# Stick-breaking attention on one Trainium2 core: units of two heads and four key blocks, with score products on row halves and value products on column halves

## Chip, cores and metric

The kernel runs on one core of a Trainium2 chip. The metric is the device time of one execution in microseconds (us); less is better. A time of a kernel is the median of its runs, and the trace is that of one profiled execution.

## What is computed

One step of a hybrid decoder layer for 1024 prompt rows and 8 decode rows: an input projection, stick-breaking attention (8 heads of 64) beside a pooling path, an output projection with residual, a mixture of experts and a gated embedding. The change is in the attention of the prompt and in what is interleaved with it.

```python
def stick_breaking(q, k, v, q_pos, k_pos, bias):
    z = jnp.einsum('bqhd,bkhd->bhqk', q.astype(jnp.float32), k.astype(jnp.float32)) * SB_SCALE
    z = z + bias.astype(jnp.float32)[None, :, None, None]
    mask = k_pos[None, :] < q_pos[:, None]
    log_beta = jax.nn.log_sigmoid(z)
    log_keep = jnp.where(mask, jax.nn.log_sigmoid(-z), 0.0)
    later = lax.cumsum(log_keep, axis=3, reverse=True) - log_keep
    a = jnp.where(mask, jnp.exp(log_beta + later), 0.0)
    return jnp.einsum('bhqk,bkhd->bqhd', a, v.astype(jnp.float32)).astype(v.dtype)
...
def finish(h, attn, pool, p, w_out, ...):
    mixed = jnp.concatenate([attn.reshape(b, t, ATTN_WIDTH), pool.astype(attn.dtype)], axis=-1)
    h = h + mixed @ w_out
    m = rmsnorm(h, g_ffn).reshape(b * t, D_MODEL)
    ...
```

The sums of logarithms are computed as products: `keep` is the sigmoid of the negated score, a scan multiplies it up from the last key to the first, and `beta` times the scanned `keep` of the next key is the weight `a`.

## The kernel before

The stage begins when the input projection is done and ends when the routing of the experts begins (lines 674 to 1031). All operands of the attention lie in SBUF: `qT` and `kT` with the 64 dimensions of an even head in partitions 0 to 63 and of the odd one in 64 to 127, `v_sb` with keys in partitions.

A *turn* is one head of one query tile: `n = (t - 1) * 8 + h`, t = 1 to 8, with t key blocks of 128. For a turn TensorE computes the scores (L826, 64 rows of the array; L829 adds the causal mask to the last block) into one of two PSUM tiles `p_sc`; ScalarE takes two sigmoids (L927, L928); VectorE scans (L986) and multiplies (L988); TensorE transposes the weights block by block into `p_at` (L839); ScalarE copies them to `aT` (L938); TensorE multiplies by the values (L850), with the transposed weights as the stationary operand and 64 value columns moving. When the eight heads of a tile are done, ScalarE copies `p_o` to `attn` (L954, "attn").

Two other kinds of work are interleaved. *Decode pages*: 64 pages of 128 cached value rows, 256 KB each, are loaded by SP through a ring of four; ScalarE rounds a page to its upper half `v_hi` (L944), VectorE subtracts to get the lower half `v_lo` (L1004; together "split"), TensorE multiplies both by the decode columns (L860, L861), all into one accumulator, the second bank of `p_sc[1]`. *Pieces*: the output projection of a finished tile T is cut into eight pieces, k = 0 to 7: transposes of `attn` with a copy to `mixT` (k = 0, L883 and L960), four groups of products with `w_out` (k = 1 to 4, L899), the residual and the gain on VectorE (L1023, L1025), transposes for the router (k = 5, 6, L907, copied by L1028) and the router's products (k = 7, L912). POOL (GpSimd) stores the finished rows and loads the next ones (L803 to L810). The order of the tiles is `jobs = [1, 2, 3, 4, 0, 5, 6, 7, 8]`, tile 0 being the decode rows.

The order is written out by hand in the list `plan`; each engine walks through it and does its own part of every entry, so within an engine everything keeps the order of the plan. An iteration puts down, in this order: the transposes of turn n ("turn"), the scores of turn n + 2, two or three pages, the splits up to three pages ahead of the next page, one or two pieces, the values of turn n. There are three buffers each of `v_hi` and `v_lo`, and page p + 3 can be split once page p is multiplied.

## Time and profile before

| | us |
|---|---|
| median of 3 runs | 1676.35 |
| lowest and highest run | 1670.82, 1677.61 |
| span of the profiled execution, first to last instruction | 1654.1 |
| median less span | 22.25 |
| TensorE busy in the span | 1427.3 (86%) |
| VectorE busy | 1049.3 (63%) |
| ScalarE busy | 845.5 (51%) |
| GpSimd busy | 240.0 (15%) |

The profiled execution is given by its span; its own total, with what lies before the first and after the last instruction, is not in the profile. Each engine's busy time is a sum over its instructions. Matmuls overlap in the array and their ends are modelled, so a TensorE that is busy all the time need not run at its peak, and a rate is read from the distance between starts. Records of a float32 product come in pairs: one product of the program is two weight loads (PEld) and two matmuls (PE) in the trace. PEclk is the granted clock as a share of 2.4 GHz.

### The profile page before, as it was taken

How to read it: one execution, taken by the hardware profiler on the slowest of the kernel's cores; microseconds unless marked ns; L12 is line 12 of the kernel's file. 1: busy time of each engine (PE TensorE's matmuls, PEld its weight loads, DVE VectorE, ACT ScalarE, POOL GpSimd, SP SyncE). 2: the span in 40 equal slices, each digit the busy share in tenths (PEclk: the TensorE clock that was granted, in tenths of full speed). 3: DMA queues.
4: the chain of work that ended last, by engine and by line, in shares of the span. 5: the costliest groups of instructions: out<-in, count | busy, mean ns of one | idle time of the engine just before them, and what ended most of it. 6: DMA issues, size and time to landing. Idle time of an engine off the chain costs nothing. (4 is left out here: it accounts for less than half of the span.)

```text
span 1654.1 us, 20293 instructions
## 1 busy us (share of the span) xinstructions
PE 1427.3 (86%) x6504; PEld 1093.8 (66%) x6504; DVE 1049.3 (63%) x1248; ACT 845.5 (51%) x1129; POOL 240.0 (15%) x244
## 2 busy tenths in 40 slices
PE   6887799789999999995488888888888888874998
PEld 4775588656566666662367777777777777754887
DVE  4687521256653355343778888888888888865453
ACT  4332421255443244431167777777777777754443
POOL 0676000000000000000311211111111111110000
PEclk9999899878997799697599999999999999996999
DMA  4765511365410011103779999999988889922431
GB/s 162 217 216 179 190 45 57 113 225 168 131 45 13 26 39 39 38 26 117 281 251 329 339 332 336 341 341 336 332 330 329 328 329 330 351 111 101 160 139 64
DMA packets 136918, 324.07 MB, mean 196 GB/s; under 512 B 12882, under 2 KB 14802, under 8 KB 135697
## 3 DMA queue, kind: packets, MB, share of 16 engines
q1 hardware_dynamic: 123760, 292.17, 50.0%
q0 software_dynamic: 13104, 31.22, 5.1%
q8 instruction: 30, 0.49, 0.1%
q14 instruction: 24, 0.19, 0.0%
HBM read 304.33 MB, written 36.02 MB: 206 GB/s over the span
## 5 line engine op out<-in xcount | busy, mean ns | idle before, releaser
L1339 DVE TENSOR_TENSOR w_lo<-w_gate,w_hi 128x1024 fp32r<-128x1024 f32 x128 | 156.6, 1225 | 61.5 <-ACT w_hi L1334 51.5
L1334 ACT ACTIVATE w_hi<-w_gate 128x1024 fp32r<-128x1024 f32 x128 | 135.8, 1063 | 107.8 <-PE p_y L1356 79.7
L986 DVE TENSOR_TENSOR_SCAN keep<-keep 128x128 f32<-128x128 f32 (+7 forms) x64 | 86.9, 1358 | 163.7 <-ACT beta L928 163.7
L1339 DVE TENSOR_TENSOR w_lo<-w_down,w_hi 128x1024 fp32r<-128x1024 f32 x128 | 155.4, 1222 | 15.2 <-ACT w_hi L1334 11.1
L1339 DVE TENSOR_TENSOR w_lo<-w_up,w_hi 128x1024 fp32r<-128x1024 f32 x128 | 153.3, 1221 | 9.6 <-ACT w_hi L1334 5.2
L1334 ACT ACTIVATE w_hi<-w_up 128x1024 fp32r<-128x1024 f32 x128 | 135.9, 1061 | 31.2 <-PE p_g L1356 31.2
L1334 ACT ACTIVATE w_hi<-w_down 128x1024 fp32r<-128x1024 f32 x128 | 135.4, 1060 | 22.4 <-PE p_u L1356 18.4
L1352 PE MATMUL p_y<-w_hi,hiddenT_hi 128*128 128x512 f32 x256 | 104.1, 406 | 47.2 <-DVE hiddenT_lo L1537 47.2
L201 PE MATMUL p_z<-w_in_hi,xT_hi 128*128 128x512 f32 x288 | 119.8, 416 | 17.6 <-DVE w_in_lo L226 14.5
L938 ACT ACTIVATE aT<-p_at 128x512 f32<-128x512 f32 (+3 forms) x96 | 43.9, 490 | 143.7 <-PE p_at L839 143.3
L202 PE MATMUL p_z<-w_in_lo,xT_hi 128*128 128x512 f32 x288 | 115.7, 402 | 0.0
L203 PE MATMUL p_z<-w_in_hi,xT_lo 128*128 128x512 f32 x288 | 115.5, 401 | 0.0
L1352 PE MATMUL p_g<-w_hi,xeT_hi 128*128 128x512 f32 x256 | 100.7, 393 | 2.4 <-DVE xeT_lo L1510 2.4
L1353 PE MATMUL p_g<-w_hi,xeT_lo 128*128 128x512 f32 x256 | 100.5, 392 | 0.0
L1353 PE MATMUL p_y<-w_hi,hiddenT_lo 128*128 128x512 f32 x256 | 100.5, 392 | 0.0
L1352 PE MATMUL p_u<-w_hi,xeT_hi 128*128 128x512 f32 x256 | 99.6, 389 | 0.0
L1353 PE MATMUL p_u<-w_hi,xeT_lo 128*128 128x512 f32 x256 | 99.6, 389 | 0.0
L475 POOL TENSOR_TENSOR prod<-w_in_raw,q_bc 128x512 f32<-128x512 f32 x64 | 86.5, 1352 | 74.1 <-DMA w_in_raw<-in_cache_k 46.6
L850 PEld LDWEIGHTS p_o<-v_sb,aT 128*128 128x128 f32 x576 | 85.2, 223 | 17.9 <-issue 10.5
L826 PE MATMUL p_sc<-kT,qT 64*128 64x512 f32 (+3 forms) x192 | 92.9, 597 | 1.5 <-PEq L509 1.5
L850 PE MATMUL p_o<-v_sb,aT 128*128 128x64 f32 x576 | 85.9, 303 | 6.1 <-ACT aT L938 6.1
L1352 PEld LDWEIGHTS p_y<-w_hi,hiddenT_hi 128*128 128x128 f32 x256 | 48.4, 189 | 63.9 <-issue 44.8
(260 smaller groups left out, 3006.1 us busy)
## 6 DMA issues: line engine op xcount, KB each, us to landing
w_gate<-in_w_gate SPq DMA_DIRECT2D x32, 2048.0 KB, 9.8
w_up<-in_w_up SPq DMA_DIRECT2D x32, 2048.0 KB, 10.1
w_down<-in_w_down SPq DMA_DIRECT2D x32, 2048.0 KB, 10.6
w_in_raw<-in_cache_k SPq DMA_DIRECT2D x64, 256.0 KB, 2.9
v_page<-in_cache_v SPq DMA_DIRECT2D x64, 256.0 KB, 2.9
x<-in_x_all SPq DMA_DIRECT2D x19, 512.0 KB, 3.4
w_in_raw<-in_w_in SPq DMA_DIRECT2D x32, 256.0 KB, 3.8
y_loaded<-expert_rows SPq DMA_DIRECT2D x8, 1024.0 KB, 7.1
```

What stands on the lines that cost most here:

```text
L201: pe.matmul(p_z[n][:], x_hi[par][:, k, :], w_hi[:, k, cs], start=(k == 0), stop=False)
L202: pe.matmul(p_z[n][:], x_hi[par][:, k, :], w_lo[:, k, cs], start=False, stop=False)
L203: ins = pe.matmul(p_z[n][:], x_lo[par][:, k, :], w_hi[:, k, cs], start=False, stop=(k == KD - 1))
L475: ins = pool.tensor_tensor(out=prod[j % Q_RING][:], in0=k_pg[j % Q_RING][:], in1=q_bc[par][:], op=ALU.mult)
L826: ins = pe.matmul(p_sc[arg % 2][:, c:c + w], qT[rows, h // 2, (t - 1) * P:t * P], kT[rows, h // 2, c:c + w], start=True, stop=not has_mask)
L850: ins = pe.matmul(p_o[:, h * HD:(h + 1) * HD], aT[(g0 + g) % 4][:, b % GRP, :], v_sb[:, b + 1, h * HD:(h + 1) * HD], start=(b == 0), stop= ...
L938: act.activation(aT[(g0 + g) % 4][:, 0:w, :], p_at[(g0 + g) % 2][:, 0:w * P].rearrange("p (b n) -> p b n", n=P), ACT.Copy).then_inc(at_cop ...
L986: chain(dve.tensor_tensor_scan(out=keep[b][:, SEQ - N:SEQ][:, ::-1], data0=keep[b][:, SEQ - N:SEQ][:, ::-1], data1=keep[b][:, SEQ - N:SEQ] ...
L1334: act.activation(w_hi[c % RING][:], raw, ACT.Copy).then_inc(hi_ready, 1)
L1339: dve.tensor_tensor(out=w_lo[c % RING][:], in0=raw, in1=w_hi[c % RING][:], op=ALU.subtract).then_inc(lo_ready, 1)
L1352: pe.matmul(out, a_hi[:, k0 + k, :], w_hi[c % RING][:, k, :], start=(first and k == 0), stop=False)
L1353: pe.matmul(out, a_lo[:, k0 + k, :], w_hi[c % RING][:, k, :], start=False, stop=False)
```

## The change

The turn of one head becomes a *unit* of two neighbouring heads (a pair `hp`) and up to four key blocks (a group `g`); a tile with more than four blocks has two units per pair, the later keys first. There are 48 units, 16 in tiles 1 to 4.

- Scores: the products of the two heads alternate, head 2hp on rows 0 to 63 into the first bank of `p_sc`, head 2hp + 1 on rows 64 to 127 into the second. Three or four blocks are cut into two halves. Scores are issued three units ahead. While the decode pages run (the first 16 units) only one of the two `p_sc` tiles is used.
- Sigmoids, scans: one per head and unit. A tile's second unit goes on from the scan value of the first. One product of both heads makes the weights, in one of three `beta` buffers.
- Values: stationary are now 64 columns of the values, moving are the 128 transposed weights. The two heads write partitions 0 to 63 and 64 to 127 of `p_o`, which so holds the result transposed. One copy ("attn") puts it into `mixT` (two buffers); piece 0, its transposes and `attn` go.
- `p_at` is one tile of two banks; one copy of a unit (L938 before) takes both heads.
- Decode pages: five per unit from the first unit on, in pairs "page p, split p + 2"; two buffers of `v_hi` and `v_lo` for three. Lower halves of even pages are computed on GpSimd, of odd pages on VectorE.
- Pieces (seven per tile) are spread evenly over the units of the tile, behind the pages.
- `decode_scores` moves to the storage of the stage before.

```diff
-        keep = [sb(p2, f"keep{i}", [P, SEQ + 1]) for i in range(2)]
-        beta = [sb(p2, f"beta{i}", [P, SEQ]) for i in range(2)]
+        keep = [sb(p2, f"keep{i}", [P, 2, SEQ + 1]) for i in range(2)]
+        beta = [sb(p2, f"beta{i}", [P, 2, CHUNK]) for i in range(3)]
         w_out = sb(p2, "w_out_sb", [P, KD, D])
         p_sc = [pb(p2, f"p_sc{i}", 2 * CHUNK) for i in range(2)]
-        p_at = [pb(p2, f"p_at{i}") for i in range(2)]
+        p_at = pb(p2, "p_at", 2 * CHUNK)
...
-        aT = [sb(p2, f"aT{i}", [P, GRP, P]) for i in range(4)]
-        attn = [sb(p2, f"attn{i}", [P, AW]) for i in range(2)]
-        mixT = sb(p2, "attn_mixed_T", [P, AW // P, P])
+        aT = [sb(p2, f"aT{i}", [P, 2, GRP, P]) for i in range(2)]
+        mixT = [sb(p2, f"attn_mixed_T{i}", [P, AW // P, P]) for i in range(2)]
...
-        v_hi, v_lo = ([sb(p2, f"v_page_{n}{i}", [P, AW], F32R) for i in range(3)] for n in ("hi", "lo"))
+        v_hi, v_lo = ([sb(p2, f"v_page_{n}{i}", [P, AW], F32R) for i in range(2)] for n in ("hi", "lo"))
...
+        units = [(t, hp, g) for t in range(1, T_ALL) for hp in range(H // 2) for g in reversed(range((t + GRP - 1) // GRP))]
+        N_ONE = 4 * (H // 2)
+
+        def unit(n):
+            t, hp, g = units[n]
+            blocks = range(g * GRP, min(t, (g + 1) * GRP))
+            return t, hp, g, blocks, len(blocks) * P
+
+        def slot(n):
+            return 0 if n < N_ONE else (n - N_ONE + 1) % 2
+
+        def before_in_slot(n):
+
+            return n - 1 if n < N_ONE else None if n == N_ONE else N_ONE - 1 if n == N_ONE + 1 else n - 2
+
+        def pair(n):
+            t, hp, _ = units[n]
+            return (t - 1) * (H // 2) + hp
+
+        def last_of_pair(q):
+            return max(n for n in range(len(units)) if pair(n) == q)
...
+        plan, pieces = [("scores", n) for n in range(3)], []
+        plan += [("split", p) for p in range(2)]
+        next_page, next_split = 0, 2
+        for n in range(len(units)):
+            t, hp, g = units[n]
+            if hp == 0 and g == (t + GRP - 1) // GRP - 1:
+                if t >= 2:
+                    pieces += [(jobs.index(t - 1), k) for k in range(1, 8)]
+                if t == 5:
+                    pieces += [(jobs.index(0), k) for k in range(1, 8)]
+            plan.append(("turn", n))
+            if n + 3 < len(units):
+                plan.append(("scores", n + 3))
+            for _ in range(min(5, NS * PAGES - next_page)):
+                plan.append(("page", next_page))
+                next_page += 1
+                if next_split < NS * PAGES:
                     plan.append(("split", next_split))
                     next_split += 1
+            left = sum(1 for q in range(n, len(units)) if units[q][0] == t)
+            for _ in range(min(len(pieces), -(-len(pieces) // left))):
+                plan.append(("piece", pieces.pop(0)))
+            plan.append(("values", n))
+            if n == 12:
+                assert next_page == NS * PAGES
+                plan.append(("mask", 0))
+            if n == 13:
+                plan.append(("samples", 0))
+            if n + 1 == len(units) or units[n + 1][0] != t:
+                plan.append(("attn", t))
...
+                for what, arg in plan:
+                    if what == "split" and arg % 2 == 0:
+                        pool.wait_ge(vhi_ready, arg + 1)
+                        pool.tensor_tensor(out=v_lo[arg % 2][:], in0=v_pg[arg % V_RING][:], in1=v_hi[arg % 2][:],
+                                           op=ALU.subtract).then_inc(vlo_ready[0], 1)
...
+                        t, hp, g, blocks, w = unit(arg)
+                        if arg == N_ONE:
+                            pe.wait_ge(decm_ready, 1)
+                        elif arg > 0:
+                            pe.wait_ge(sig_done, before_in_slot(arg) + 1)
+                        masked = blocks[-1] == t - 1
+                        sc = p_sc[slot(arg)]
+                        half = w // 2 if w > 2 * P else w
+                        for c in range(0, w, half):
+                            for hh in range(2):
+                                rows = slice(HD * hh, HD * hh + HD)
+                                ins = pe.matmul(sc[:, hh * CHUNK + c:hh * CHUNK + c + half], qT[rows, hp, (t - 1) * P:t * P],
+                                                kT[rows, hp, g * CHUNK + c:g * CHUNK + c + half], start=True,
+                                                stop=not masked or c + half < w)
+                        if masked:
+                            for hh in range(2):
+                                ins = pe.matmul(sc[:, hh * CHUNK + w - P:hh * CHUNK + w], ident_b[:], mask_b[:], start=False, stop=True)
...
+                        pe.wait_ge(at_copied, turns_to[what, arg])
+                        for hh in range(2):
+                            for i in range(len(blocks)):
+                                ins = pe.transpose(p_at[:, hh * CHUNK + i * P:hh * CHUNK + (i + 1) * P], beta[arg % 3][:, hh, i * P:(i + 1) * P], ident[:])
+                        ins.then_inc(at_done, 1)
...
+                        for i, b in enumerate(blocks):
+                            for hh in range(2):
+                                h = 2 * hp + hh
+                                ins = pe.matmul(p_o[HD * hh:HD * hh + HD, hp * P:(hp + 1) * P], v_sb[:, b + 1, h * HD:(h + 1) * HD],
+                                                aT[arg % 2][:, hh, i, :], start=(i == 0 and blocks[-1] == t - 1),
+                                                stop=(i == len(blocks) - 1 and g == 0))
                         ins.then_inc(o_done, 1)
...
-                        pe.matmul(p_dec, w_dec[b % 2][:, j, :], v_hi[arg % 3][:], start=(arg == 0), stop=False)
-                        ins = pe.matmul(p_dec, w_dec[b % 2][:, j, :], v_lo[arg % 3][:], start=False, stop=(arg == NS * PAGES - 1))
+                        pe.matmul(p_dec, w_dec[b % 2][:, j, :], v_hi[arg % 2][:], start=(arg == 0), stop=False)
+                        ins = pe.matmul(p_dec, w_dec[b % 2][:, j, :], v_lo[arg % 2][:], start=False, stop=(arg == NS * PAGES - 1))
...
+                        if arg >= 3:
+                            act.wait_ge(at_done, turns_to["turn", arg - 3] + 1)
+                        if pair(arg) >= 2:
+                            act.wait_ge(a_done, last_of_pair(pair(arg) - 2) + 1)
+                        for hh in range(2):
+                            h = 2 * hp + hh
+                            sc = p_sc[slot(arg)][:, hh * CHUNK:hh * CHUNK + w]
+                            act.activation(keep[pair(arg) % 2][:, hh, off:off + w], sc, ACT.Sigmoid, bias=nb_c[:, h:h + 1], scale=-SCALE)
+                            ins = act.activation(beta[arg % 3][:, hh, 0:w], sc, ACT.Sigmoid, bias=pb_c[:, h:h + 1], scale=SCALE)
+                        ins.then_inc(sig_done, 1)
...
+                        act.activation(aT[arg % 2][:].rearrange("p a b n -> p a (b n)")[:, :, 0:w],
+                                       p_at[:].rearrange("p (a n) -> p a n", a=2)[:, :, 0:w], ACT.Copy).then_inc(at_copied, 1)
...
-                        if arg >= 3:
-                            act.wait_ge(page_done, arg - 2)
-                        act.activation(v_hi[arg % 3][:], v_pg[arg % V_RING][:], ACT.Copy).then_inc(vhi_ready, 1)
+                        if arg >= 2:
+                            act.wait_ge(page_done, arg - 1)
+                        act.activation(v_hi[arg % 2][:], v_pg[arg % V_RING][:], ACT.Copy).then_inc(vhi_ready, 1)
...
-                        act.activation(attn[arg % 2][:], p_o[:], ACT.Copy).then_inc(attn_copied, 1)
+                            act.wait_ge(w_done, fills[jobs.index(arg - 2), "h1"] + 1)
...
+                        for hh in range(2):
+                            row = kp[:, hh, off:off + w][:, ::-1]
+                            first = 1.0 if blocks[-1] == t - 1 else kp[:, hh, off + w:off + w + 1]
+                            ins = dve.tensor_tensor_scan(out=row, data0=row, data1=row, initial=first, op0=ALU.mult, op1=ALU.bypass)
+                            if hh == 0:
+                                chain.n += 1
+                                ins.then_inc(dve_chain, 1)
+                        chain(ins)
+                        dve.tensor_tensor(out=beta[arg % 3][:, :, 0:w], in0=beta[arg % 3][:, :, 0:w], in1=kp[:, :, off + 1:off + w + 1],
                                           op=ALU.mult).then_inc(a_done, 1)
...
-                        dve.wait_ge(vhi_ready, arg + 1)
-                        dve.tensor_tensor(out=v_lo[arg % 3][:], in0=v_pg[arg % V_RING][:], in1=v_hi[arg % 3][:],
-                                          op=ALU.subtract).then_inc(vlo_ready, 1)
+                        if j % 2 == 1:
+                            dve.wait_ge(vhi_ready, arg + 1)
+                            dve.tensor_tensor(out=v_lo[arg % 2][:], in0=v_pg[arg % V_RING][:], in1=v_hi[arg % 2][:],
+                                              op=ALU.subtract).then_inc(vlo_ready[1], 1)
```

## Rows read from the trace of the kernel before

**Rows 1.** The profile page's first line.
```profile
span 1654.1 us, 20293 instructions
```
**Rows 2.** Windows: us; busy time (instructions) per engine; granted clock, DMA share, GB/s.
```profile
315.80:500.40 184.60, 165.93 (x663) 106.65 (x664) 106.36 (x188) 88.50 (x177) 6.78 (x12) 0.84 0.45 150
500.40:744.60 244.20, 237.71 (x1071) 155.80 (x1070) 109.04 (x95) 93.47 (x142) 7.38 (x14) 0.87 0.09 31
744.60:771.80 27.20, 20.67 (x61) 10.42 (x60) 4.25 (x7) 2.35 (x4) 1.05 (x2) 0.83 0.10 39
```
**Rows 3.** Waits from 312 to 755: total us, times, longest us.
```profile
PE p_sc L860 <- DVE v_page_lo L1004: 8.4, 6, 3.2
...
PE p_w L907 <- DVE hT L1028: 5.9, 5, 1.4
```
**Rows 4.** Windows of three shorter stretches, columns as in rows 2.
```profile
315.80:354.10 38.30, 25.66 (x91) 16.35 (x91) 22.37 (x51) 18.77 (x46) 2.02 (x3) 0.72 0.82 294
...
559.10:668.30 109.20, 106.65 (x516) 66.67 (x516) 53.51 (x47) 45.62 (x70) 3.37 (x7) 0.99 0.09 29
668.30:695.60 27.30, 26.32 (x97) 19.68 (x96) 11.30 (x10) 9.81 (x13) 1.37 (x3) 0.54 0.17 58
```
**Rows 5.** Timeline of TensorE, tile 8: start, us to the last end, instructions.
```profile
714.66 3.60 PE L899 MATMUL p_w<-w_out_sb,pool_mixed_T 128*128 128x512 f32 x8
718.09 1.89 PE L850 MATMUL p_o<-v_sb,aT 128*128 128x64 f32 x16
719.82 1.05 PE L839 MATMUL p_at<-ident,beta 128*128 128x128 f32 x8
720.80 1.98 PE L826 MATMUL p_sc<-kT,qT 64*128 64x512 f32 x4
722.71 0.23 PE L829 MATMUL p_sc<-causal_mask,ident_bf 128*128 128x128 bf16 x1
```
**Rows 6.** Timeline of TensorE, values in tile 7, next group at 674.11.
```profile
671.23 3.09 PE L850 MATMUL p_o<-v_sb,aT 128*128 128x64 f32 x14
```
**Rows 7.** Timeline of TensorE: first product after the attention's last value.
```profile
747.19 6.18 PE L899 MATMUL p_sc<-w_out_sb,attn_mixed_T 128*128 128x512 f32 x8 [0.69 <-ACT attn_mixed_T L960]
```
**Rows 8.** Timeline, one turn of 256 columns with three splits.
```profile
386.48 0.48 ACT L927 ACTIVATE keep<-p_sc,per_partition 128x256 f32<-128x256 f32 x1 [0.34 <-PE p_sc L829]
...
387.21 1.67 ACT L944 ACTIVATE v_page_hi<-v_page 128x512 fp32r<-128x512 f32 x3
...
387.35 0.69 DVE L986 TENSOR_TENSOR_SCAN keep<-keep 128x256 f32<-128x256 f32 x1 [0.86 <-ACT beta L928]
```
**Rows 9.** Timeline of TensorE: a page that waited, pages in a stream.
```profile
343.39 0.50 PE L860 MATMUL p_sc<-v_page_hi,decode_columns 128*128 128x512 f32 x1 [1.42 <-DVE v_page_lo L1004]
343.73 0.40 PE L861 MATMUL p_sc<-v_page_lo,decode_columns 128*128 128x512 f32 x1
...
367.95 0.39 PE L860 MATMUL p_sc<-v_page_hi,decode_columns 128*128 128x512 f32 x1
...
368.41 0.39 PE L860 MATMUL p_sc<-v_page_hi,decode_columns 128*128 128x512 f32 x1
```
**Rows 10.** Groups of VectorE by line and shape: busy us, mean ns | idle before.
```profile
L1004 DVE TENSOR_TENSOR v_page_lo<-v_page,v_page_hi 128x512 fp32r<-128x512 f32 x64 | 42.1, 688 | 15.9 <-ACT v_page_hi L944 15.2
...
L988 DVE TENSOR_TENSOR beta<-beta,keep 128x1024 f32<-128x1024 f32 x8 | 9.8, 1225 | 0.3
L986 DVE TENSOR_TENSOR_SCAN keep<-keep 128x512 f32<-128x512 f32 x8 | 9.8, 1223 | 21.2 <-ACT beta L928 21.2
```
**Rows 11.** Timeline of GpSimd and VectorE in the input stage.
```profile
53.93 1.26 POOL L475 TENSOR_TENSOR prod<-w_in_raw,q_bc 128x512 f32<-128x512 f32 x1 [0.25 <-POOL prod L475]
55.45 1.95 POOL L475 TENSOR_TENSOR prod<-w_in_raw,q_bc 128x512 f32<-128x512 f32 x1 [0.25 <-POOL prod L475]
...
54.63 1.65 DVE L445 TENSOR_TENSOR squares<-z_qk,stats 128x1024 f32<-128x1024 f32 x1
```
**Rows 12.** Timeline of ScalarE: the first copy of transposed weights.
```profile
325.64 0.26 ACT L938 ACTIVATE aT<-p_at 128x128 f32<-128x128 f32 x1
```

More of the change, by code:

```diff
@@ L715, in build @@
         s_c2 = sem("const2_loaded")
-        jobs = [1, 2, 3, 4, 0, 5, 6, 7, 8]
-        plan = [("scores", 0), ("scores", 1)]
-        plan += [("split", p) for p in range(3)]
-        pieces, next_page, next_split = [], 0, 3
-        for t in range(1, T_ALL):
-            if t >= 2:
-                pieces += [(jobs.index(t - 1), k) for k in range(8)]
-            if t == 5:
-                pieces += [(jobs.index(0), k) for k in range(8)]
-            for h in range(H):
-                n = (t - 1) * H + h
-                plan.append(("turn", n))
-                if n + 2 < (T_ALL - 1) * H:
-                    plan.append(("scores", n + 2))
-                for _ in range(min(0 if n < 3 else 3 if n < 17 else 2, NS * PAGES - next_page)):
-                    plan.append(("page", next_page))
-                    next_page += 1
-                while next_split < min(next_page + 3, NS * PAGES):
+        units = [(t, hp, g) for t in range(1, T_ALL) for hp in range(H // 2) for g in reversed(range((t + GRP - 1) // GRP))]
@@ L749, in build @@
-            plan.append(("attn", t))
-        assert not pieces
-        plan += [("piece", (jobs.index(T_ALL - 1), k)) for k in range(8)]
-        group_of, n_groups = {}, 0
-        for what, arg in plan:
-            if what == "turn":
-                group_of[arg] = n_groups
-                n_groups += (arg // H + 1 + GRP - 1) // GRP
-            elif what == "samples":
-                group_of["samples"] = n_groups
-                n_groups += 1
-        fills = {}
+            left = sum(1 for q in range(n, len(units)) if units[q][0] == t)
@@ new lines, in build @@
+            for _ in range(min(len(pieces), -(-len(pieces) // left))):
[8 more added lines that the diff above has]
+                plan.append(("attn", t))
+        assert not pieces
+        plan += [("piece", (jobs.index(T_ALL - 1), k)) for k in range(1, 8)]
@@ L763, in build @@
+        fills, turns_to, n_turns = {}, {}, 0
         for what, arg in plan:
@@ L765, in build @@
                 j, k = arg
-                name = {0: "mix", 2: "h0", 4: "h1", 5: "t0", 6: "t1", 7: "logits"}.get(k)
-                if name and not (name == "mix" and jobs[j] == 0):
+                name = {2: "h0", 4: "h1", 5: "t0", 6: "t1", 7: "logits"}.get(k)
+                if name:
                     fills[j, name] = len(fills)
+            if what in ("turn", "samples"):
+                turns_to[what, arg] = n_turns
+                n_turns += 1
         def bank(j, name):
@@ L846, in _ @@
+                        if hp == 0 and t >= 2:
                             pe.wait_ge(attn_copied, t - 1)
[L847 to L851 removed]
+                        pe.wait_ge(at_copied, turns_to["turn", arg] + 1)
```

129 lines of the change are left out of this document (37 added, 92 removed).

## The prediction, made before the changed kernel was run

> **What bounds the kernel now.** I read the page for the span [rows 1], then the windows cut at the ends of the attention's stages [rows 2], the waits inside them, and the timeline of TensorE. The attention, with its work on decode pages and on the output projection, is one block from 315.8 to 771.8; the expert weights are loaded only behind it, so what it gains or loses moves everything after it. Inside, the reader is to see that TensorE sets the pace: it is busy 166 of 184.6 us while the four short query tiles are done (t = 1 to 4, half 1 from here) and 238 of 244.2 in the four long ones (half 2), while VectorE and ScalarE are busy about half the time [rows 2]. Its waits are few: 8.4 us in all for pages, and five of 1.2 us for transposed rows of the router [rows 3]. The granted clock is the second thing to see: 0.84 and 0.87 on average, made of stretches near 0.99 and stretches at 0.54, with TensorE busy in both [rows 4]. 0.5 is 1.2 GHz, so half 1 spent about 59 us and half 2 about 64 us at the lower level and lost half of each: 30 and 32 us.
>
> **Prices at 2.4 GHz** [rows 5]. A float32 product is two records. A record of 512 columns takes 0.43 us (eight in 3.43), so 0.107 per 128 columns; a value record with 64 moving columns 0.108 (16 in 1.73) and a transpose 0.107, the same since both load 128 stationary columns. Eight transposes leave 0.13 of their 0.98 us to the scores behind them, and the four score records (1.71) leave 0.20 of 1.91 before the mask: entering and leaving the use of half the rows costs 0.33 us. At 1.2 GHz it doubles: 14 value records in 2.88 us [rows 6].
>
> **Part by part.**
> *Score products.* Today 36 key blocks for 8 heads at 0.213 us: 61 us. Now two heads on row halves alternate. No row shows two products in the array at once, so there are two bounds: nothing overlaps (61 us), or one head's second record runs beside the other's first. Then the four or eight records of a unit become 3 or 5 in a row: 0.32, 0.64, 0.80, 1.07 us for 1 to 4 blocks, 11.3 us in half 1 and 28.4 in half 2. I take the overlap: the 0.33 us show that row halves are handled as a mode of their own.
> *Value products.* Today 576 records of 0.108: 62 us. After, 128 columns move per record, 0.107 us again, so the swap alone gives nothing; with the column halves side by side 4n records become (4n + 1)/2: 0.27, 0.48, 0.70, 0.91 us a unit, 9.4 and 24.0 us. Bounds 62 and 33; I take 33 with the scores' reason.
> The Trainium skill, TensorE: Matmul & The Clock Gate, section Part 3: Packing small matmuls, says that a weight load overlaps running products only when the row groups differ. Column halves share all rows, so by that rule each record would pay its load and the value products would gain nothing, some 29 us on the sum. This trace disagrees for the full array: records on the same rows follow each other at 0.107 us, with no room for a load between.
> *Mode changes.* 64 turns become 48 units, but the values pay 0.33 too: 16 x 0.66 in half 1, as much as 32 x 0.33 today, and 32 x 0.66 in half 2, 10.6 more. Bounds 0 and 10.6; I take all.
> *Gone:* four transposes per tile (0.43 us, 3 in all), a copy and a wait; at the very end the first projection starts 2.6 us behind the last value [rows 2, 7], of which one copy stays: 2 us gained.
> *ScalarE, VectorE* get 192 sigmoids for 128 and 96 scans for 64. Their idle half covers it: a long unit is 4 x 0.56 and a copy near 1 us against 5.5 us of TensorE. Without the cover 64 more sigmoids cost some 12 us.
>
> *Decode pages, the term against the change.* Today a turn has two or three pages and the split buffers hold three, filled in the turn before. Now each of the first 13 units has five pages with two buffers: its pages 3 to 5 can be split only when pages 1 to 3 are multiplied. On ScalarE these splits stand behind the four sigmoids of the scores that TensorE issues just ahead of the pages; on VectorE the odd lower halves stand behind two scans and a product. TensorE waits in order, and projection pieces, values and the next turn are queued behind it.
> Walk from the end of the scores, 256 columns: 0.2 us to the first sigmoid, four at a spacing of 0.37 [rows 8]: 1.7; upper half 0.6: 2.3; on VectorE two scans of 0.69 and a product of 512 columns, with gaps 2.2 [rows 8, 10]: 3.9; lower half 0.69 [rows 10]: 4.6; page 0.74 [rows 9]: 5.4. The fifth page's halves follow, partly behind that: block end at 7.4. With 512 columns: sigmoids like the upper half's 0.56 each, to 2.5; VectorE 2 x 1.24 + 1.23 [rows 10] to 6.2; lower half 6.9; page 7.7; last page 8.2 or 9.9 by parity: 9.0. Between them 8.2, for 128 columns 6.8. Over 13 units: 6.8 + 4 x 7.4 + 4 x 8.2 + 3 x 9.0 + 7.7 (four pages) = 104 us. Today the 64 pages stream at 0.46 us [rows 9], 29 us. DMA is close behind: the first four units fetch 20 pages and the projection's weights, 9.4 MB, 32 us at today's 294 GB/s [rows 4], against 46 us that they last by these prices; I add nothing.
> *Even lower halves on GpSimd.* Such an operation takes 1.26 us there; beside a VectorE operation with two SBUF inputs 1.95, and that one 1.65 [rows 11] instead of 1.23 [rows 10]. I add 0.45 us per block, 6 us; bounds 0 and 32 x 1.26 = 40.
>
> *Half 1 rebuilt at 2.4 GHz:* start until the first copy at 325.6 [rows 12] 10; blocks 104 + 6; 80 transposes 8.6; scores 11.3, values 9.4, mode changes 10.6; three projection jobs of 32 x 0.43 + 24 x 0.11 = 16.4: 49; router waits 3.6: 213. *Half 2:* scores 28.4, values 24.0, mode changes 21.2, masks near 2, 208 transposes 22.3, five jobs 82, waits 6: 186.
> *Clock.* In half 1 TensorE will stand still for two thirds of each block. Behind such a stretch I expect the lower level: on three lone pages per block 0.35 us each (13 us), and on pieces, values and turns behind them some 2.4 us in nine units (22): 35 us, bounds 10 and 60. In half 2 the array does the same work in less time; today's loss of 32 us may stay or vanish: 15, bounds 0 and 31.
> Sum: half 1 213 + 35 - 184.6 = +63; half 2 186 + 15 - 244.2 = -43; end -2. In all +18 on a span of 1654.1 us; the 22 us between span and median (1676.35) stay: **1695 us**.
>
> **Rivals.**
> *A, the clock pays for it (faster).* If the fuller array holds 2.4 GHz through the whole attention, even behind page blocks: 213 + 186 - 428.8 - 2 = -32: 1644 us. For: 559 to 668 ran at 0.99 with transposes and router inside [rows 4]. Against: the first 38 us, where pages come singly, ran at 0.72 [rows 4]. It decides when the two clock losses together stay below some 22 us.
> *B, no overlap in the array.* Half 1 gets back 18 us, half 2 37, with the clock some 58: 1753 us. For: no row shows an overlap.
> The Trainium skill's rule on weight loads, cited above, would make B true of the values at least; the 0.107 us of full-array records speak against it.
> *C, GpSimd and VectorE exclude each other fully:* 40 for 6 us: 1729 us. For: the 1.95 and 1.65 us. Against: both are less than the sum of the two.
> The Trainium skill, SBUF — State Buffer, Who interferes with whom, states an exclusive lock between GpSimd's reads and VectorE operations with two SBUF inputs, which is C; the stretched rows agree that they meet, not that each waits for all of the other.
> *D, the page waits are hidden:* if splits ran a unit ahead, blocks would be some 45 us for 104: 1636 us. The order of the plan and two buffers speak against it.
>
> **Numbers.** Half a per cent, 8.4 us, is about what a measurement here can tell from none. Forecast 0.52 (its own range 1675 to 1730; 0.38 of it slower, 0.13 same, 0.01 faster), A 0.23 (0.21 faster, 0.02 same), B 0.13, C 0.07, D 0.05. Faster 0.27, same 0.15, slower 0.58. From 1645 to 1752 leaves out D, half of A and half of B.
>
> **What would show it.** Right: score records of two heads starting less than 0.25 us apart at 512 columns; a unit's 16 value records within 1 us; TensorE waiting 60 us or more for lower halves over 13 units; t = 4 ending some 250 us after the start instead of 184.6; t = 5 to 8 in some 200. Wrong: page waits under 30 us, a clock above 0.95 through half 1, or value records still 0.107 us apart.

## The result and the profile after

The changed kernel takes 1701.68 us (median of 4 runs, 1700.56 to 1704.68) against 1676.98 us for the kernel before in the same job (1670.82 to 1685.26): the ratio is 1.0142, 95% interval 1.0097 to 1.0186. It is slower, as forecast, and 7 us above the number given. A ratio leaves out runs of before that are more than 1.5% above its fastest in the job, so below it can lie above the quotient of the medians.

The profiled execution took 1704.68 us at a span of 1702.8, so 1.9 us lie around the span. The page's first lines, and its row of the granted clock over 40 slices:

```profile
span 1702.8 us, 20438 instructions
...
PE 1387.5 (81%) x6600; PEld 1050.6 (62%) x6600; DVE 1051.7 (62%) x1232; ACT 844.3 (50%) x1137; POOL 283.9 (17%) x276
...
PEclk9998899757676979999569999999999999996999
```

The spans differ by 48.7 us [rows 1], the medians by 24.7. The profile of before shows one of its quickest executions; the first experiment is on that.

The windows of after for half 1, half 2 and the end, cut as in [rows 2] (us; busy us and instructions on PE, PEld, DVE, ACT, POOL; clock, DMA share, GB/s):

```profile
319.70:581.50 261.80, 178.08 (x693) 103.55 (x693) 105.66 (x145) 86.52 (x166) 50.45 (x44) 0.71 0.33 106
581.50:796.20 214.70, 186.72 (x1142) 114.93 (x1140) 110.77 (x124) 95.79 (x162) 7.39 (x14) 0.91 0.10 35
796.20:819.00 22.80, 17.05 (x58) 8.78 (x56) 4.26 (x7) 1.75 (x3) 1.06 (x2) 0.95 0.12 47
```

Half 1 is 77 us longer than before, half 2 is 29.5 shorter, the end 4.4 shorter, and the attention starts 3.9 later. The last is scatter: in the runs of the changed kernel below, whose order is altered only inside the attention, it starts anywhere from 312.7 to 318.5. In half 1 TensorE is idle for 84 us where it was for 19, and its clock fell from 0.84 to 0.71: the loss is waiting, and working slowly after waiting. The waits of TensorE from 312 to 800 (total us, times, longest):

```profile
PE p_sc L883 <- DVE v_page_lo L1025: 45.0, 17, 6.9
PE p_w L925 <- DVE hT L1049: 26.6, 7, 6.3
PE p_sc L883 <- POOL v_page_lo L820: 17.5, 8, 3.8
PE p_sc L883 <- DVEq L1022: 8.0, 3, 5.8
PE p_w L930 <- DVE hT L1049: 4.1, 1, 4.1
```

Pages wait 70.5 us in all, where [rows 3] has 8.4; the router's transposes wait 26.6 for `hT`, where it has 5.9, and the router's products another 4.1, where the trace of before has 2.7. One page block of 384 columns shows the chain. TensorE:

```profile
392.77 0.92 PE L849 MATMUL p_sc<-kT,qT 64*128 64x192 f32 x8
...
393.72 0.48 PE L883 MATMUL p_sc<-v_page_hi,decode_columns 128*128 128x512 f32 x1
...
400.31 0.80 PE L883 MATMUL p_sc<-v_page_hi,decode_columns 128*128 128x512 f32 x1 [5.43 <-DVE v_page_lo L1025]
400.90 0.63 PE L884 MATMUL p_sc<-v_page_lo,decode_columns 128*128 128x512 f32 x1
...
404.06 4.38 PE L917 MATMUL p_w<-w_out_sb,attn_mixed_T 128*128 128x512 f32 x6
```

VectorE in the same block:

```profile
395.98 1.81 DVE L1003 TENSOR_TENSOR_SCAN keep<-keep 128x384 f32<-128x384 f32 x2 [2.86 <-ACT beta L949]
397.82 1.84 DVE L1008 TENSOR_TENSOR beta<-beta,keep 128x768 f32<-128x768 f32 x1
399.58 0.68 DVE L1025 TENSOR_TENSOR v_page_lo<-v_page,v_page_hi 128x512 fp32r<-128x512 f32 x1
```

And GpSimd:

```profile
397.06 1.78 POOL L820 TENSOR_TENSOR v_page_lo<-v_page,v_page_hi 128x512 fp32r<-128x512 f32 x1 [12.37 <-ACT v_page_hi L962]
403.19 1.27 POOL L820 TENSOR_TENSOR v_page_lo<-v_page,v_page_hi 128x512 fp32r<-128x512 f32 x1 [4.35 <-ACT v_page_hi L962]
```

Two pages go at once; the lower half of the next stands behind two scans and the product of the scores that TensorE issued just ahead of the pages, and starts at 399.58. When TensorE goes on, its records take 0.63 us instead of 0.39: it stood still for 5.4 us and the clock is down. From the end of the scores at 393.7 to the piece behind the block at 404.06 it is 10.4 us, where the prediction's walk, between its prices for 256 and 512 columns, had 8.2.

What the change was made for is there too. TensorE in a hot unit of tile 8, and a unit with one key block:

```profile
636.74 0.44 PE L872 MATMUL p_o<-aT,v_sb 128*64 128x128 f32 x4
637.11 1.09 PE L862 MATMUL p_at<-ident,beta 128*128 128x128 f32 x8
...
755.26 1.09 PE L872 MATMUL p_o<-aT,v_sb 128*64 128x128 f32 x16
756.28 1.09 PE L862 MATMUL p_at<-ident,beta 128*128 128x128 f32 x8
757.31 1.13 PE L849 MATMUL p_sc<-kT,qT 64*128 64x256 f32 x8
758.37 0.28 PE L854 MATMUL p_sc<-causal_mask,ident_bf 128*128 128x128 bf16 x2
```

From start to next start, 16 value records take 1.02 us and eight score records 1.06. Both are two heads with four key blocks, as many products as one head with eight blocks before, which took 1.73 and 1.91 us [rows 5].

### The profile page after: what moved, and what is told of

It reads as the page before. It is cut to its first block and busy times, and to the rows that moved or that the text cites. A ratio compares the mean times of both kernels' runs of the same rounds, so it can differ in the third digit from the quotient of the medians.

```text
span 1702.8 us, 20438 instructions
## 1 busy us (share of the span) xinstructions
PE 1387.5 (81%) x6600; PEld 1050.6 (62%) x6600; DVE 1051.7 (62%) x1232; ACT 844.3 (50%) x1137; POOL 283.9 (17%) x276
## 5 line engine op out<-in xcount | busy, mean ns | idle before, releaser
L1003 DVE TENSOR_TENSOR_SCAN keep<-keep 128x512 f32<-128x512 f32 (+3 forms) x96 | 97.1, 1053 | 152.1 <-ACT beta L949 151.9
L956 ACT ACTIVATE aT<-p_at 128x1024 f32<-128x1024 f32 (+3 forms) x48 | 39.0, 812 | 176.6 <-PE p_at L862 176.6
L883 PE MATMUL p_sc<-v_page_hi,decode_columns 128*128 128x512 f32 x64 | 42.3, 661 | 70.5 <-DVE v_page_lo L1025 45.0
L1377 PE MATMUL p_y<-w_lo,hiddenT_hi 128*128 128x512 f32 x256 | 80.3, 395 | 0.0
L201 PEld LDWEIGHTS p_z<-w_in_hi,xT_hi 128*128 128x128 f32 x288 | 56.6, 197 | 38.0 <-DVE w_in_lo L226 15.5
```

Source lines behind the costliest of these rows:

```text
L201: pe.matmul(p_z[n][:], x_hi[par][:, k, :], w_hi[:, k, cs], start=(k == 0), stop=False)
L883: pe.matmul(p_dec, w_dec[b % 2][:, j, :], v_hi[arg % 2][:], start=(arg == 0), stop=False)
L956: act.activation(aT[arg % 2][:].rearrange("p a b n -> p a (b n)")[:, :, 0:w], p_at[:].rearrange("p (a n) -> p a n", a=2)[:, :, 0:w], ACT.C ...
L1003: ins = dve.tensor_tensor_scan(out=row, data0=row, data1=row, initial=first, op0=ALU.mult, op1=ALU.bypass)
L1377: ins = pe.matmul(out, a_hi[:, k0 + k, :], w_lo[c % RING][:, k, :], start=False, stop=(last and k == 1))
```

## Experiments

All medians of before, in the four jobs, lie between 1676.89 and 1681.10 us, so medians of different jobs can be set side by side to about 5 us.

**The kernel before again.** No edit.

> The kernel before, unchanged, for a second profile of it. Its first profile had a span of 1654.1 us while its runs took 1671 to 1685. If that profile was a lucky one, the new span lies near 1672 and the difference sits in stretches at the lower clock in the attention (half 1 at 184.6 us, half 2 at 244.2). If the two stages repeat within 3 us, the extra time lies outside the attention. Ratio to the kernel before: 1.00.

Measured: 1670.71 us over 10 runs (1650.44 to 1693.39), ratio 0.998 (0.9871 to 1.0089). The profiled execution took 1652.76 us:

```profile
span 1650.9 us, 20293 instructions
```

Here too 1.9 us lie around the span. The runs of this kernel go in step with the clock: 1650.44 us at 0.925 averaged over the span, 1693.39 at 0.899. After's four lie within 4.1 us. So the 22 us between span and median in the prediction were no work outside the span: the profiled execution of before was some 20 us quicker than its median. Trace against trace the change costs 49 us, median against median 25; the rest is what the kernel before loses in its usual executions. Where it loses that is not shown: this second profile is again of a quick execution, and its two halves last 184.80 and 243.90 us, as in [rows 2].

**The five pages of a unit in three places.** The same work and buffers; only the order changes. `pages(c)` puts down the next c pages, each followed by a split.

```diff
             plan.append(("turn", n))
+            pages(2)
             if n + 3 < len(units):
                 plan.append(("scores", n + 3))
-            for _ in range(min(5, NS * PAGES - next_page)):
...
                 plan.append(("piece", pieces.pop(0)))
+            pages(2)
             plan.append(("values", n))
+            pages(1)
```

> The changed kernel with the five pages of a unit put in three places: two behind the transposes, two behind the projection pieces, one behind the values. Same buffers, same GpSimd work. Theory (pages 3 to 5 of a block wait for a chain over ScalarE and VectorE or GpSimd): page waits of TensorE fall from 70 to 20 us or less, half 1 from 262 to about 200 us, the whole to about 1640. Rival (the loss of half 1 is GpSimd and VectorE shutting each other out, or the clock for other reasons): half 1 stays above 240, the whole above 1685.

Measured: 1642.06 us (1641.34 to 1642.64), ratio 0.9769 (0.9722 to 0.9816): 60 us under the changed kernel. Windows of after for t = 2 to 4 and t = 5:

```profile
371.70:581.50 209.80, 144.82 (x587) 86.46 (x587) 79.06 (x100) 63.03 (x113) 34.52 (x30) 0.74 0.24 74
581.50:659.05 77.55, 61.98 (x291) 35.17 (x290) 29.26 (x40) 22.88 (x45) 3.17 (x6) 0.85 0.12 41
```

and of the spread kernel for the same tiles:

```profile
367.76:519.80 152.04, 117.96 (x585) 72.67 (x584) 71.39 (x100) 63.02 (x114) 32.88 (x30) 0.89 0.33 101
519.80:597.05 77.25, 61.60 (x289) 34.99 (x290) 29.15 (x39) 22.85 (x46) 3.15 (x6) 0.85 0.12 41
```

The page waits of the spread kernel over the whole attention, but for two rows of 3.6 us together:

```profile
PE p_sc L889 <- DVE v_page_lo L1031: 13.4, 10, 4.1
PE p_sc L889 <- POOL v_page_lo L826: 8.8, 9, 2.5
PE p_sc L889 <- ACT v_page_hi L968: 4.3, 2, 3.3
```

Nearly all of the gain is in t = 2 to 4: 57.8 us less. Page waits are 30.1 us for 70.5 in all, and in these three tiles 15.9 for 55.0 (39.1 less). TensorE is busy 26.9 us less there with the same instructions, at 0.89 for 0.74; the waits for `hT` rise by 8.2 us. The three make the 57.8. t = 5 is untouched, and t = 1 lasts 51 to 52 us in either. The block behind the scores is the loss; the units themselves are a gain.

**Head loops not alternated.**

```diff
-                        for c in range(0, w, half):
-                            for hh in range(2):
+                        for hh in range(2):
+                            for c in range(0, w, half):
...
-                        for i, b in enumerate(blocks):
-                            for hh in range(2):
+                        for hh in range(2):
+                            for i, b in enumerate(blocks):
```

> The changed kernel with all score products, and all value products, of the first head before those of the second. Theory (one head's second record runs beside the other head's first): units of three and four blocks lose 0.32 and 0.43 us in the scores, units of two to four blocks 0.27, 0.48 and 0.70 us in the values, 35 us in all at 2.4 GHz, so about 1740. Rival (the array does one product at a time and the records are only shorter): no change, 1702 within 5.

Measured: 1709.56 us (1707.86 to 1712.08), ratio 1.0175 (1.0125 to 1.0225): 8 us over the changed kernel. TensorE in a unit of tile 5:

```profile
594.33 1.58 PE L872 MATMUL p_o<-aT,v_sb 128*64 128x128 f32 x16
595.84 0.44 PE L862 MATMUL p_at<-ident,beta 128*128 128x128 f32 x2
596.21 1.14 PE L849 MATMUL p_sc<-kT,qT 64*128 64x256 f32 x8
597.28 0.55 PE L925 MATMUL p_w<-ident,h_times_g 128*128 128x128 f32 x3
```

Scores still take 1.07 us, values 1.51 for 1.02. My theory that the order of issue makes the overlap fell for the row halves: four records of one head in a row still ran beside those of the other. For the column halves it held in part. That the halves do overlap is not settled by this; the last experiment is on that.

**The kernel before with page blocks.** Two split buffers, and five pages behind the scores of every second turn; lower halves all on VectorE.

```diff
-                for _ in range(min(0 if n < 3 else 3 if n < 17 else 2, NS * PAGES - next_page)):
+                for _ in range(min(0 if n % 2 else 5, NS * PAGES - next_page)):
                     plan.append(("page", next_page))
                     next_page += 1
-                while next_split < min(next_page + 3, NS * PAGES):
...
+                    if next_split < NS * PAGES:
+                        plan.append(("split", next_split))
+                        next_split += 1
...
```

> The kernel before with the page plan of the changed one alone: two split buffers, blocks of five pages in every second turn, split two pages ahead, all lower halves on VectorE. Attention otherwise as before. Theory (the block of pages is what costs): a block takes 5.2 to 6.5 us where it streamed in 2.3, 38 us in all and 10 to 20 more by the clock: 1720 to 1735. Rival (the loss comes with the new units or with GpSimd): under 1692.

Measured: 1740.14 us (1731.70 to 1743.73), ratio 1.0355 (1.0305 to 1.0406). Its halves:

```profile
319.20:549.70 230.50, 193.35 (x664) 115.16 (x665) 108.57 (x188) 90.92 (x178) 6.75 (x12) 0.75 0.37 120
549.70:819.40 269.70, 263.15 (x1070) 169.87 (x1068) 109.06 (x95) 93.55 (x143) 7.36 (x14) 0.78 0.08 28
```

The page pattern alone, without units, costs the old kernel 46 us in half 1 (230.5 for 184.6 [rows 2]): page waits are 32.3 us for 8.4, and TensorE is busy 27 us longer with the same instructions, at 0.75 for 0.84. That the total is above what I gave is half 2: 269.7 us for 244.2 in an order that, with no pages left, is that of before, at a clock of 0.78 for 0.87. Why the clock stayed low there is open.

**All lower halves on VectorE.** GpSimd computes none; the rest is the changed kernel.

```diff
-                    if what == "split" and arg % 2 == 0:
-                        pool.wait_ge(vhi_ready, arg + 1)
-                        pool.tensor_tensor(out=v_lo[arg % 2][:], in0=v_pg[arg % V_RING][:], in1=v_hi[arg % 2][:],
-                                           op=ALU.subtract).then_inc(vlo_ready[0], 1)
...
-                        if j % 2 == 1:
-                            dve.wait_ge(vhi_ready, arg + 1)
...
```

> The changed kernel with the lower halves of even pages on VectorE too; GpSimd computes none. Theory (GpSimd and VectorE stretch each other only by part of an operation, and GpSimd's lower half stands off the chain more often than VectorE's, which waits behind two scans and a product): taking GpSimd away gains at most the 6 us that the prediction gave to the stretch, but each even page then waits behind the scans as the odd one does, so page waits rise from 70 to 85-105 us and the time from 1702 to 1710-1735 us. Rival (GpSimd and VectorE exclude each other fully, the prediction's case C, so GpSimd costs some 40 us): 1660-1675 us, with page waits below 50 us.

Measured: 1689.92 us (1687.01 to 1694.05), ratio 1.0176 (1.0134 to 1.0218): 12 us under the changed kernel, between my theory and the rival. Half 1 lasts 252.8 us for 261.8, and page waits are 62.2 in all for 70.5; the main row:

```profile
PE p_sc L879 <- DVE v_page_lo L1020: 60.4, 24, 5.8
```

Both were wrong. I had said the even page would now wait behind the scans as the odd one does; but each block already pays that wait once, since one of its third and fourth pages is VectorE's, and the other lower half only adds 0.69 us behind it. And GpSimd does cost more than the 6 us of the prediction, though far from 40; the 12 us are its price less what VectorE pays for the 32 lower halves that it takes over. In VectorE's groups the scan of 512 columns goes from this in the changed kernel

```profile
L1003 DVE TENSOR_TENSOR_SCAN keep<-keep 128x512 f32<-128x512 f32 x48 | 62.3, 1340 | 88.2 <-ACT beta L949 88.1
```

to this without GpSimd:

```profile
L999 DVE TENSOR_TENSOR_SCAN keep<-keep 128x512 f32<-128x512 f32 x48 | 58.1, 1251 | 87.2 <-ACT beta L945 87.1
```

**Pages spread and pieces apart.** The pages as in the second experiment; in addition the first piece of a unit stands ahead of the scores.

```diff
+            take = [pieces.pop(0) for _ in range(min(len(pieces), -(-len(pieces) // left)))]
+            plan += [("piece", p) for p in take[:1]]
             if n + 3 < len(units):
                 plan.append(("scores", n + 3))
...
+            plan += [("piece", p) for p in take[1:]]
             plan.append(("values", n))
```

> The pages in three places as in the run before (1642 us), and the first piece of each unit ahead of the scores, so that the two groups of transposes for the router stand in different places of a unit, and their copies on VectorE stand ahead of the unit's scans. Theory (the waits for hT, 43 us in that run with those for h and the router's copy, are one scratch bank whose copy stands behind two scans): the waits for hT fall under 10 us, the tile t = 5 from 77 to 62-68 us, and the time to 1605-1622 us. Rival (the transposes wait for the products of the layer above, whatever the order, or the copy ahead of the scans delays the next unit's weights by as much): t = 5 stays above 74 us and the time at 1636-1648 us.

Measured: 1633.65 us (1631.93 to 1638.51), ratio 0.9700 (0.9636 to 0.9763). The time came between what I gave and the rival: t = 5 fell from 77 to 69.5 us and t = 6 to 8 from 137 to 131, but t = 2 and 3 rose by 5, at a clock of 0.81 for 0.92 and 0.89.

**Only the pieces apart.** The blocks of five pages stay behind the scores, the first piece goes ahead of them.

> The changed kernel with its blocks of five pages left behind the scores, and only the first piece of each unit moved ahead of the scores. Theory (the router's waits are a term of their own, 31 us where the prediction had 10): the waits for hT fall under 10 us, page waits stay at 65-80 us, t = 5 falls from 77 to 62-68 us, and the time from 1702 to 1670-1685 us. Rival (what TensorE doesn't wait for hT it waits for pages or for weights right after): 1695-1705 us.

Measured: 1676.38 us (1673.99 to 1681.20), ratio 1.0082 (1.0025 to 1.0139): 25 us under the changed kernel, with page waits of 72.7. What the piece's place does is seen in tile 5. In the changed kernel, TensorE:

```profile
601.38 0.66 PE L925 MATMUL p_w<-ident,h_times_g 128*128 128x128 f32 x4
608.33 1.12 PE L925 MATMUL p_w<-ident,h_times_g 128*128 128x128 f32 x4 [6.29 <-DVE hT L1049]
```

and VectorE:

```profile
603.96 2.46 DVE L1003 TENSOR_TENSOR_SCAN keep<-keep 128x512 f32<-128x512 f32 x2 [3.51 <-ACT beta L949]
606.45 1.22 DVE L1008 TENSOR_TENSOR beta<-beta,keep 128x1024 f32<-128x1024 f32 x1
607.59 0.68 DVE L1049 COPY hT<-p_w 128x512 f32<-128x512 f32 x1
```

The two groups of transposes (k = 5 and 6) are neighbours in a unit and share one bank; the copy that empties it stands on VectorE behind the scans of the scores issued before it. With the scores between the two groups, the second follows at once:

```profile
590.71 0.60 PE L930 MATMUL p_w<-ident,h_times_g 128*128 128x128 f32 x4
591.24 1.13 PE L854 MATMUL p_sc<-kT,qT 64*128 64x256 f32 x8
592.31 0.66 PE L930 MATMUL p_w<-ident,h_times_g 128*128 128x128 f32 x4
```

In t = 6 to 8 the changed kernel has one piece per unit; there the copy of k = 5 stands behind the scans of one unit's scores and TensorE waits for it in the next unit, 10.8 us in three waits. The windows of this run for t = 5 and for t = 6 to 8:

```profile
569.30:635.80 66.50, 57.20 (x292) 32.54 (x292) 26.95 (x35) 23.00 (x46) 3.17 (x6) 0.92 0.14 48
635.80:766.70 130.90, 120.58 (x849) 77.33 (x848) 84.00 (x89) 71.78 (x118) 4.22 (x8) 0.97 0.09 33
```

t = 5 falls from 77.55 to 66.5 us, t = 6 to 8 from 137.2 to 130.9, and t = 2 to 4 by 7. Of these 25 us, waits make 11; the other 14 are TensorE's busy time on the same instructions, at a higher clock (0.92 for 0.85 in t = 5). The waits for `hT` don't fall under 10 us as I had expected: 19.2 remain for 30.7, 15.4 of them now before the router's products (k = 7).

**Products in the page waits.** Nobody reads them; they only keep TensorE at work. From the fifth unit on, five products of 512 columns stand ahead of the third page of a block and one ahead of the fifth, 53 in all (not 54, as I counted ahead).

```diff
                     elif what == "page":
...
+                        if arg >= 20:
+                            for _ in range({2: 5, 4: 1}.get(arg % 5, 0)):
+                                pe.matmul(p_sc[1][:, CHUNK:2 * CHUNK], ident[:], kT[:, 0, 0:CHUNK], start=True, stop=True)
```

> The changed kernel with products that nobody reads in the page waits: five of 512 columns ahead of the third page of a block and one ahead of the fifth, from the fifth unit on (nine units, 54 products, 23 us at 2.4 GHz). Theory (behind the page waits the granted clock is lower, and in t = 2 to 4 this costs 27 us beside the waits themselves: TensorE is busy 145 us there and 118 us when the pages are spread): the granted clock of t = 2 to 4 rises from 0.74 to 0.88 or more and the time falls by 15-27 us, to 1675-1687 us. Rival (the clock doesn't hang on TensorE standing still, or these products take longer than the waits that they fill): clock below 0.80 there and 1700-1725 us.

Measured: 1685.26 us (1675.98 to 1688.91), ratio 1.0182 (1.0147 to 1.0218): 16 us under the changed kernel with more work. Its window for t = 2 to 4:

```profile
365.00:556.20 191.20, 161.50 (x693) 89.50 (x692) 77.21 (x100) 62.35 (x113) 34.29 (x30) 0.94 0.26 81
```

The clock is 0.94 for 0.74, and the stretch is 18.6 us shorter. So the low clock of t = 2 to 4 hangs on TensorE standing still in the blocks, and is a price of its own, on top of the waits.

**Pages spread, pieces apart only once the pages are done.** As in the sixth experiment, but the piece goes ahead of the scores from the fourteenth unit on (`first = take[:1] if n >= 13 else []`).

> The pages in three places as in the run at 1642 us; the first piece of a unit ahead of the scores only from the fourteenth unit on, when no page is left. Theory (the two terms add: the page block gave 60 us, the router's waits 18 to 25 us; the earlier run with both, 1634 us, lost part of it because the piece ahead of the scores pushed the scores and so the sigmoids, scans and lower halves back while pages ran): t = 2 and 3 stay at 53 and 57 us, t = 5 falls from 77 to 66-70 us, t = 6 to 8 from 137 to 131 us, and the time to 1618-1628 us. Rival (the terms don't add; what is gained on the router is lost to a lower clock): 1632-1642 us.

Measured: 1625.22 us (1621.73 to 1627.27), ratio 0.9834 (0.9784 to 0.9884). t = 2 and 3 last 53.5 and 57.1 us, as with the pages spread alone; t = 5 lasts 69.5 and t = 6 to 8 131.0, 8 and 6 us less than there, where the pieces alone gave 11 and 6. So from t = 5 on most of the second term adds to the first, and the piece ahead of the scores does harm only while pages run. That it does so by pushing the scores back is my explanation; no run takes it apart.

**The same without GpSimd.** All lower halves on VectorE, as in the fifth experiment.

> The same with the lower halves of even pages on VectorE too, none on GpSimd. Theory (an operation on GpSimd of 1.37 us beside VectorE costs more than the 0.69 us that VectorE would take, as the run without GpSimd showed by 12 us in blocks): 4 to 12 us less than the kernel beside it in this job. Rival (with the pages spread, VectorE's queue of scans is what a page waits for, and GpSimd is the way around it): 2 to 15 us more.

Measured: 1619.54 us (1615.66 to 1624.54), ratio 0.9816 (0.9766 to 0.9867), 5.7 us under its neighbour, and the fastest kernel here. Its window for t = 2 to 4:

```profile
364.80:507.30 142.50, 114.23 (x584) 69.90 (x584) 78.19 (x120) 62.45 (x114) 4.74 (x9) 0.91 0.35 108
```

The runs of the two overlap in range, so the gain of the last step is small beside its noise; its place, t = 2 to 4 (151 us with GpSimd, 142.5 without), speaks for it.

**The halves taken away.** Both heads' scores read rows 0 to 63, and from t = 2 on both heads' values write partitions 0 to 63.

```diff
-                                rows = slice(HD * hh, HD * hh + HD)
+                                rows = slice(0, HD)
...
-                                ins = pe.matmul(p_o[HD * hh:HD * hh + HD, hp * P:(hp + 1) * P], v_sb[:, b + 1, h * HD:(h + 1) * HD],
+                                lo = HD * hh if t == 1 else 0
+                                ins = pe.matmul(p_o[lo:lo + HD, hp * P:(hp + 1) * P], v_sb[:, b + 1, h * HD:(h + 1) * HD],
```

> The changed kernel with its work left in place and the halves taken away: both heads' scores use rows 0 to 63 (the even head's operands twice), and from t = 2 on both heads' values write partitions 0 to 63; so scores and weights of odd heads and half of the result are not those of the reference. Theory (the halves run side by side, and each long unit saves 0.64 us of scores and 0.70 us of values at 2.4 GHz by it): eight score records again last 1.7 us, 16 value records 1.7 us, and the time rises by 45-58 us, to 1747-1760 us. Rival (records of half the rows or columns are shorter by themselves, without a neighbour): records as in the changed kernel, 1700-1710 us.

Measured: 1756.57 us (1754.92 to 1759.05), ratio 1.0632 (1.0594 to 1.0671): 55 us over the changed kernel. TensorE in a unit of tile 7:

```profile
800.54 1.96 PE L873 MATMUL p_o<-aT,v_sb 128*64 128x128 f32 x16
802.43 1.09 PE L862 MATMUL p_at<-ident,beta 128*128 128x128 f32 x8
803.45 1.99 PE L849 MATMUL p_sc<-kT,qT 64*128 64x256 f32 x8
805.38 0.28 PE L854 MATMUL p_sc<-causal_mask,ident_bf 128*128 128x128 bf16 x2
```

The same numbers of records of the same shapes take 1.89 us (values) and 1.93 (scores) on one half, 1.02 and 1.06 on two. The overlap is what saves, and it is worth 55 us.

## Why the prediction was right, and where its sum was not

*The direction, and the page blocks.* This step held. The walk gave 104 us for the 64 pages; page waits of 70.5 us and 29 us of streaming at the rate of before make 99.5. Spreading the pages takes 60 us away (1642.06), about what case D priced (1636, 59 us under the forecast), but not as D had it: some 40 us are page waits, and 27 are work done faster, which D did not count.

*The overlap (case B).* Right in kind, too timid in size. I let the second record of one head run beside the first of the other, 5 of 8 in a row, and added 0.33 us of mode change: 1.40 us a long unit for scores and 1.24 for values. It is 1.06 and 1.02. On one half it is 0.87 us more in either case, half of the eight or sixteen records' 1.71; about 0.2 remain for scores and 0.17 for values. Units of one block give the same (0.37 us for four value records). By these, 0.43, 0.63, 0.86 and 1.06 us for scores of 1 to 4 blocks and 0.37, 0.59, 0.81 and 1.02 for values, the two cost 23.1 us in half 1 for the 31.3 given, and 56.4 in half 2 for 73.6. Case B's price, 1753 us, is near what the kernel without halves took (1756.57), in part by chance: 1753 is the forecast and 58 us, and of these 58 it gave half 1 18, where its own prices leave 13 (34 us without overlap for the 11.3 and 9.4). Without the halves, half 1 is 19 us longer than in the changed kernel and half 2 35.

In the Trainium skill, TensorE: Matmul & The Clock Gate, section Part 3: Packing small matmuls, the rule on weight loads, taken alone, would have left the column halves, which share all rows, without a gain. The same section of the Trainium skill lists a speedup of 2.38 for three column strips of 32, which the prediction passed over. Here two column halves gained: 1.89 us on one half, 1.02 on two.

*GpSimd and VectorE (case C).* Sized 6 us; without GpSimd half 1 is 9 us shorter in the trace, 8 of them in page waits, and the median 12. In the block shown, a product of 0.96 us (its mean where GpSimd is idle) took 1.84 beside a GpSimd operation that itself took 1.78 for 1.27: the two ran side by side for 1.02 us, and the product lost 0.88. The Trainium skill, SBUF — State Buffer, Who interferes with whom, states an exclusive lock between the two; the rows of this block agree with it, or nearly. What failed is case C's price, which let all 32 GpSimd operations cost their whole time, 40 us: the net is 12.

*Router waits: the term that was furthest off for its size.* I gave 1.2 us for each of eight, 3.6 and 6 us, from [rows 3]. They came to 9.5 in half 1 and, with those for the bank's other readers, to 26.5 in half 2. In the diff I saw the pieces spread evenly, and missed that with two per unit (t = 2 to 5) k = 5 and 6 fall side by side, on one bank, with VectorE's copy behind two long scans, and that with one per unit (t = 6 to 8) the copy still stands behind them. Moving the first piece of each unit ahead of the scores gave 25 us.

*The clock.* 35 us in half 1, bounds 10 to 60. Counted as in the prediction, a mean of 0.71 is 152 us at the lower level; TensorE is busy 68% of half 1, so 103 us of work lost half: some 52. In half 2 the mean of 0.91 makes 17 us for 15. Case A fell: the clock did not stay up, but filling the waits raised it to 0.94 and gave back 16 us even with 53 products added.

*The sum.* Half 1: 213 less 8 (units), less 10 (page blocks with GpSimd's share, 110 given, 99.5 measured), plus 6 (router) and 52 (clock) makes 253; measured 261.8. Half 2: 186 less 17, plus 20 and 17, makes 206; measured 214.7. The 9 us left in each half I could not place; the count of the clock is itself an estimate.

*The offset.* "The 22 us between span and median stay" was wrong. 1.9 us lie outside the span; the other 20 were the distance of a quick execution from its kernel's median, and the changed kernel has no such distance. On the traces the sum was +18 and came out at +48.7. So 1695 is near 1701.68 because the sum was 31 us too low and the offset 20 too high (the profiled run of after is 3 us above its median). What the prediction got by its own steps is the sign and the place; the size is in part luck.

Of the signs listed ahead, score records close together (eight in 1.06 us, 0.13 apart on average), value records within about 1 us (1.02), page waits over 60 (70.5), t = 4 ending some 250 us after the start (261.8) and t = 5 to 8 in some 200 (214.7) came. None of the signs of being wrong did.

## What to carry to other kernels

When work that fills gaps is regrouped, walk one group through each engine's queue: three buffers were enough for two or three pages in a turn, two were not enough for five (five with more buffers was not run), and what stands ahead of the refill on VectorE (here two scans that were issued one step earlier) is the price of every group. Cost a change by its parts: here the units gain some 55 us by their halves, the page order lost 60 and the order of the pieces 25, and the same units with their fillers placed apart run at 1619.54 us, 3.4% under the median of before in that job (ratio 0.9816). Before a span is set against a median, look at how the runs scatter and at the clock of the profiled one.

## What the runs showed of the hardware

- Two float32 products on row halves ran side by side in full, whatever the order of issue: eight records of 256 columns in 1.06 us when alternated, 1.07 when all of one head came first, 1.93 on one half. Column halves need the alternation: 1.02 alternated, 1.51 one head after the other, 1.89 on one half.
- TensorE filled with products that nobody reads ran t = 2 to 4 at a granted clock of 0.94 instead of 0.74, and the kernel was 16 us quicker with them.
- The same program scattered by 2.6% (1650.44 to 1693.39 us) in step with its granted clock, 0.925 to 0.899, while the four runs of its changed form kept within 0.3%.
